# Half of a bias table loaded and half copied on chip, with the values' first piece moved ahead of it

**Profile.** One profiled execution on the slowest core, in us unless ns is written; L12 is line 12 of the kernel. 1 busy time (PEld: TensorE's weight loads), 2 busy tenths in 40 slices (PEclk: granted clock), 3 DMA queues, 4 the chain that ended last, 5 costly groups with the idle time before them and its releaser, 6 DMA issues.

```text
span 175.6 us, 2375 instructions; the slowest of 8 cores (170.0 to 175.6 us)
## 1 busy us (share of the span) xinstructions
PE 151.6 (86%) x880; PEld 112.1 (64%) x880; DVE 100.4 (57%) x165; ACT 62.1 (35%) x100; POOL 45.4 (26%) x47
## 2 busy tenths in 40 slices
PE   6976979899999999999109999889699999999950
PEld 4545768687888688536107878668488736556730
DVE  0067565756685677700046373999997960483074
ACT  2205255135541680004352336329052532133300
POOL 6504123022202202500064772906505000000000
PEclk9996999999999999999755999999999999999995
DMA  4999999996989999999999974594794999720001
GB/s 48 284 266 282 305 363 355 298 321 227 357 230 298 314 350 343 195 209 250 248 364 349 353 271 133 135 375 172 186 397 141 320 273 351 242 71 0 4 0 60
DMA packets 14116, 42.75 MB, mean 243 GB/s; under 512 B 2148, under 2 KB 2532, under 8 KB 14104
## 3 DMA queue, kind: packets, MB, share of 16 engines
q1 hardware_dynamic: 13380, 41.44, 75.8%
q10 hardware_dynamic: 724, 1.16, 2.9%
HBM read 42.29 MB, written 0.30 MB: 243 GB/s over the span
## 4 chain that ended last, share of the span: by engine, by line
PE 51%; DMA 21%; DVE 12%; issue 8%; SPq 4%; ACT 2%; DVEq 0%; ACTq 0%
DMA raw<-in_stream 15%; PE ps L941 8%; PE ps L858 7%; PE ps L859 6%; PE ps L860 6%; DMA before_kt<-in_stream 6%; PE ps L895 5%; SPq L375 3%; PE ps L1169 3%; PE ps L1070 3%; PE ps L1014 3%; DVE raw_lo L621 2%; PE ps L1031 2%; PE ps L891 2%; DVE lg L744 2%
## 5 line engine op out<-in xcount | busy, mean ns | idle before, releaser
L621 DVE TENSOR_TENSOR raw_lo<-raw,w_hi 128x1024 fp32r<-128x1024 f32 x10 | 17.9, 1788 | 24.2 <-ACT w_hi L485 24.2
L446 POOL TENSOR_TENSOR raw_lo<-raw,w_hi 128x1024 fp32r<-128x1024 f32 x8 | 19.8, 2479 | 36.7 <-ACT w_hi L485 36.7
L452 POOL TENSOR_TENSOR h_lo<-h_full,h_hi 128x512 fp32r<-128x512 f32 x8 | 11.9, 1494 | 41.2 <-ACT h_full L540 41.2
L485 ACT ACTIVATE w_hi<-raw 128x1024 fp32r<-128x1024 f32 x18 | 18.8, 1053 | 4.5 <-DMA raw<-in_stream 4.5
L494 ACT ACTIVATE lg<-lg,small 128x512 f32<-128x512 f32 x12 | 8.7, 724 | 31.2 <-DVE small L722 31.2
L858 PE MATMUL ps<-w_hi,h_hi 128*128 128x512 f32 x32 | 13.2, 413 | 3.1 <-DVE raw_lo L621 3.1
L941 PE MATMUL ps<-raw,ho 128*64 128x512 f32 x64 | 15.4, 603 | 0.0
L722 DVE CUSTOM_DVE_ANT_0 lg<-ps,tb 128x512 f32<-128x512 f32 x12 | 8.2, 686 | 12.5 <-PE ps L860 12.5
L895 PE MATMUL ps<-h_hi,w_hi 128*128 128x512 f32 x48 | 13.2, 414 | 0.0
L895 PE MATMUL ps<-h_lo,w_hi 128*128 128x512 f32 x48 | 13.2, 393 | 0.0
L859 PE MATMUL ps<-raw_lo,h_hi 128*128 128x512 f32 x32 | 13.0, 405 | 0.0
(11 more groups left out here) (192 smaller groups left out, 313.1 us busy)
## 6 DMA issues: line engine op xcount, KB each, us to landing
raw<-in_stream SPq DMA_DIRECT2D x62, 512.0 KB, 8.1
before_kt<-in_stream SPq DMA_DIRECT2D x5, 512.0 KB, 10.7
tb<-in_stream SPq DMA_DIRECT2D x3, 512.0 KB, 15.4
raw<-in_stream SPq DMA_DIRECT2D x6, 256.0 KB, 13.5
tb<-bias_rows SPq DMA_DIRECT2D x2, 512.0 KB, 12.8
tb<-bias_rows ACTq DMA_DIRECT2D x2, 512.0 KB, 17.0
before_kt<-in_stream SPq DMA_DIRECT2D x1, 256.0 KB, 10.8
tb<-in_stream SPq DMA_DIRECT2D x1, 256.0 KB, 14.0
```

The source lines that it names most:

```text
L446: nc.gpsimd.tensor_tensor(part(1, n), src, part(0, n).bitcast(F32), ALU.subtract).then_inc(lo_pool, 1)
L452: nc.gpsimd.tensor_tensor(hlv[:, k, :], h_full[:, SEQ * (k % 2):SEQ * (k % 2) + SEQ], hhv[:, k, :].bitcast(F32), ALU.subtract).then_inc(hl ...
L485: nc.scalar.activation(part(0, n), src, ACT.Copy).then_inc(hi_set, 1)
L621: nc.vector.tensor_tensor(part(1, n), src, part(0, n).bitcast(F32), ALU.subtract).then_inc(lo_dve, 1)
```

**Starting point.**

- time, median of 2 runs: 184.58 us (179.12 and 190.05)
- time of the profiled execution: 177.39 us
- its span on core 3: 175.6 us (170.0 to 175.6 over the cores)
- TensorE busy: 151.6 us, 86%
- VectorE / ScalarE / GpSimd busy: 57% / 35% / 26%
- moved by DMA: 42.75 MB, mean 243 GB/s
- bias rows: four DMAs of 512 KB: 12.8 us (SyncE's) and 17.0 us (ScalarE's) from issue to landing

**Task.**

```python
h = x * (1 + scl[:, None]) + shift[:, None]
qa, ka, va, za, qb, kvb, gb, zb = jnp.split(h @ w_in, IN_OFFSETS, axis=-1)
...
bias = bias_tbl[:, :, t5_bucket(dist * dist_scale)]
logits = jnp.where(mask, logits + bias[:, :, None], NEG)
...
kc = compress(k_c, cmp_pe[0], cmp_w1[0], cmp_w2[0])     # silu(blocks @ w1) @ w2
vc = compress(v_c, cmp_pe[1], cmp_w1[1], cmp_w2[1])
...
y = jnp.concatenate([o_a * jax.nn.silu(za), o_b * jax.nn.silu(zb)], axis=-1) @ w_out
return layer_norm(ALPHA * x + (1 + gate[:, None]) * y, ln_g, ln_b)
```

**Modification.** The DMAs now fill lanes 0 to 31 and 64 to 95 alone, each with 544 numbers per row instead of 512. Lanes 32 to 63 and 96 to 127 are copied from them, 32 numbers further on, by ScalarE and GpSimd. The four rows of the first eight units are loaded and copied first, the four of the dilated heads later, during unit 1 and behind. ScalarE issues all bias DMAs. In the stream a value piece stands ahead of the two compressor pieces of its group, and TensorE takes two halves of a value piece in even units and two compressor pieces in odd ones. The small `w2` is laid out per lane and loaded after the second compressor piece.

```diff
@@ -50,6 +50,8 @@
 
 Q_A, K_A, V_A, Z_A, Q_B, KV_B, G_B_COL, Z_B = 0, 512, 1024, 1536, 2048, 2560, 3328, 3352
 TROW = SEQ + OWN
+HALF_OWN = OWN // 2
+TW = SEQ + HALF_OWN
 PC = 1024
 NRAW = 12
 EARLY = 10
@@ -67,7 +69,7 @@
     STREAM += [(u, _k) for u in (("ash", "p1", "x", "asc") if _k else ("ash", "asc", "p1", "x"))]
 STREAM += [("ka", m) for m in range(2)] + [("q", k) for k in range(KT)]
 for _m in range(4):
-    STREAM += [("w1", 2 * _m), ("va", _m), ("w1", 2 * _m + 1)] + [("gate", g) for g in ((), (0, 1), (2, 3, 4), (5, 6, 7))[_m]]
+    STREAM += [("va", _m), ("w1", 2 * _m), ("w1", 2 * _m + 1)] + [("gate", g) for g in ((), (0, 1), (2, 3, 4), (5, 6, 7))[_m]]
 STREAM += [("z", k) for k in range(KT)] + [("wo", r) for r in range(KT)]
 PLACE = {u: n for n, u in enumerate(STREAM)}
 
@@ -138,7 +140,7 @@
 
         with nc.sbuf_tensor("before_tb", [P, (EARLY - IN_KT) * PC], F32R) as before_tb:
             pass
-        tb = sb("tb", PAIRS * SEQ)
+        tb = sb("tb", PAIRS * TW)
         qd_hi = sb("qd_hi", PAIRS * P, F32R)
         qd_lo = sb("qd_lo", PAIRS * P, F32R)
         bt = sb("bt", 16 * BW, F32R)
@@ -237,8 +239,8 @@
         small_in, c_in, own_in, gbw_sem, late_in = (sem(n) for n in ("small_in", "c_in", "own_in", "gbw_in", "late_in"))
         raw_in = [sem(f"raw_in{b}") for b in range(NRAW)]
         early_in = [sem(f"early_in{n}") for n in range(EARLY)]
-        row_out, t_in, w2_loaded, res_in, out_done = (
-            sem(n) for n in ("row_out", "t_in", "w2_loaded", "res_in", "out_done"))
+        row_out, t_in, t_act, t_pool, w2_loaded, res_in, out_done = (
+            sem(n) for n in ("row_out", "t_in", "t_act", "t_pool", "w2_loaded", "res_in", "out_done"))
         consts_set, pool_step, dve_step, act_step = (sem(n) for n in ("consts_set", "pool_step", "dve_step", "act_step"))
         c_mm, cb_set, row_mm, row_set = (sem(n) for n in ("c_mm", "cb_set", "row_mm", "row_set"))
         ada_set = sem("ada_set")
@@ -356,13 +358,21 @@
             if UNITS[n][0] == "a":
                 eng.wait_ge(pv_done, 1)
 
-        def bias_half(eng, half):
-
-            for n in range(IN_KT, EARLY):
-                raw_free(eng, n)
-            for h0, step, r0 in ((H_A + R_B * half, 1, 0), (half, 2, 4)):
-                src = bass.AP(rows.tensor, h0 * TROW, [[1, OWN], [step * TROW, 4], [1, SEQ]])
-                eng.dma_start(T[OWN * half:OWN * half + OWN, r0:r0 + 4, :], src).then_inc(t_in, 16)
+        def bias_rows(eng, late):
+
+            if not late:
+                eng.wait_ge(row_out, 16)
+                for n in range(IN_KT, EARLY):
+                    raw_free(eng, n)
+            for half in range(2):
+                h0, step, r0 = (half, 2, 4) if late else (H_A + R_B * half, 1, 0)
+                src = bass.AP(rows.tensor, h0 * TROW, [[1, HALF_OWN], [step * TROW, 4], [1, TW]])
+                eng.dma_start(T[OWN * half:OWN * half + HALF_OWN, r0:r0 + 4, :], src).then_inc(t_in, 16)
+
+        def lower_rows(half, late):
+
+            a, r0 = OWN * half, 4 * late
+            return (T[a + HALF_OWN:a + OWN, r0:r0 + 4, 0:SEQ], T[a:a + HALF_OWN, r0:r0 + 4, HALF_OWN:TW])
 
         block = ctx.enter_context(nc.Block())
 
@@ -387,11 +397,11 @@
                     sp.wait_ge(row_set, 1)
                     sp.dma_start(rows, trow).then_inc(row_out, 16)
 
-            sp.wait_ge(row_out, 16)
-            bias_half(sp, 0)
-            sp.dma_start(W2, w2_in.rearrange("v j p d -> p v j d")).then_inc(w2_loaded, 16)
-            for n in range(after_q, len(STREAM)):
+            load(after_q)
+            for n in range(after_q + 1, len(STREAM)):
                 load(n)
+                if n == PLACE["w1", 1]:
+                    sp.dma_start(w2[:, :], w2_in).then_inc(w2_loaded, 16)
                 if n == PLACE["z", 0]:
                     piece_used(sp, W1[3])
                     sp.dma_start(bg_row, bgate).then_inc(bg_in, 16)
@@ -462,16 +472,28 @@
                     ins = nc.gpsimd.tensor_tensor(dst[:, :, 1, :], src, dst[:, :, 0, :].bitcast(F32), ALU.subtract)
                 ins.then_inc(bts_set, 1)
 
+            def bias_copy(late):
+                pool.wait_ge(t_in, 32 * late + 32)
+                dst, src = lower_rows(1, late)
+                nc.gpsimd.tensor_copy(dst, src).then_inc(t_pool, 1)
+                pool.wait_ge(t_pool, late + 1)
+
             blocks_split(0)
+            pool.wait_ge(bts_set, 1)
+            bias_copy(0)
             split_lo(W1[0])
             split_lo(W1[1])
 
-            pool.wait_ge(t_in, 64)
+            pool.wait_ge(t_act, 1)
             pool.wait_ge(consts_set, 7)
             nc.gpsimd.tensor_copy(TC[:, :, 0:N_CMP], T[:, 0:R_B, CMP_LEN - 1:SEQ:CMP_STRIDE]).then_inc(tc_set, 1)
             split_lo(W1[2])
             blocks_split(1)
-            for n in W1[3:]:
+            for n in W1[3:6]:
+                split_lo(n)
+            lo_wait(pool, W1[5])
+            bias_copy(1)
+            for n in W1[6:]:
                 split_lo(n)
 
         @block.scalar
@@ -483,6 +505,11 @@
                 src = landed(act, SPLIT[n])
                 part_free(act, n)
                 nc.scalar.activation(part(0, n), src, ACT.Copy).then_inc(hi_set, 1)
+
+            def bias_copy(late):
+                act.wait_ge(t_in, 32 * late + 32)
+                dst, src = lower_rows(0, late)
+                nc.scalar.activation(dst, src, ACT.Copy).then_inc(t_act, 1)
 
             def exps(n):
                 act.wait_ge(lg_set, n + 1)
@@ -559,20 +586,19 @@
             keys_hi(3, 3, p1_done, 6)
             split_hi(KA[1])
             keys_hi(4, 4, ka_done, 1)
-            act.wait_ge(row_out, 16)
-            bias_half(act, 1)
+            bias_rows(act, 0)
+            split_hi(VA[0])
             queries_y()
             queries_hi(0)
             queries_hi(1)
-            split_hi(W1[0])
             keys_hi(5, 5, ka_done, 2)
-            split_hi(VA[0])
             act.wait_ge(gb_done, 1)
             nc.scalar.activation(eg, bank(OB_BANK, 0, 24), ACT.Exp, scale=-1.0).then_inc(gb_exp, 1)
+            bias_copy(0)
+            split_hi(W1[0])
             split_hi(W1[1])
 
-            hi_at = {0: (W1[2],), 1: (VA[1],), 2: (W1[3], W1[4]), 3: (VA[2],), 4: (W1[5], W1[6]), 5: (VA[3],),
-                     6: (W1[7],)}
+            hi_at = {0: (VA[1],), 1: (W1[2], W1[3]), 2: (VA[2],), 3: (W1[4], W1[5]), 4: (VA[3],), 5: (W1[6], W1[7])}
             for i in range(NU):
                 if i == 8:
                     hidden_rows()
@@ -589,6 +615,10 @@
                 evac(i - 2)
                 for n in hi_at.get(i, ()):
                     split_hi(n)
+                if i == 1:
+                    bias_rows(act, 1)
+                if i == 6:
+                    bias_copy(1)
 
             act.wait_ge(z_done, 1)
             nc.scalar.activation(yz, bank(Z_BANK), ACT.Copy).then_inc(yz_set, 1)
@@ -717,9 +747,10 @@
                     nc.vector.tensor_tensor(v3, v3, mnc.unsqueeze(2).to_broadcast([P, R_B, CW]), ALU.subtract)\
                         .then_inc(lg_set, 1)
                 else:
-                    if n == 0:
-                        dve.wait_ge(t_in, 64)
-                    nc.vector.tensor_tensor_reduce(out=lg[:, o:o + SEQ], in0=bank(S_BANK + n % 2), in1=T[:, r, :],
+                    if n in (0, 8):
+                        dve.wait_ge(t_act, n // 8 + 1)
+                        dve.wait_ge(t_pool, n // 8 + 1)
+                    nc.vector.tensor_tensor_reduce(out=lg[:, o:o + SEQ], in0=bank(S_BANK + n % 2), in1=T[:, r, 0:SEQ],
                                                    scale=1.0, scalar=3e38, op0=ALU.add, op1=ALU.min,
                                                    accum_out=mn[:, n:n + 1]).then_inc(lg_set, 1)
 
@@ -773,7 +804,7 @@
                     nc.vector.scalar_tensor_tensor(out=gacc[:, :], in0=src, scalar=c_col[:, m:m + 1], in1=gacc[:, :],
                                                    op0=ALU.mult, op1=ALU.add).then_inc(gate_used, 1)
 
-            lo_at = {1: (VA[1],), 3: (VA[2],), 5: (VA[3],)}
+            lo_at = {0: (VA[1],), 2: (VA[2],), 4: (VA[3],)}
             for i in range(NU):
                 logits(i)
                 if i >= 1:
@@ -1122,8 +1153,12 @@
 
             for i in range(NU):
                 scores(i)
-                if i < 8:
+                if i < 8 and i % 2 == 0:
                     project_va(i)
+                    turn(i - 2)
+                    project_va(i + 1)
+                elif i < 8:
+                    compress1(i - 1)
                     turn(i - 2)
                     compress1(i)
                 elif i == 8:
@@ -1269,7 +1304,7 @@
         "in_c": a["c"][0],
         "in_bgate": b_ada[None, 2 * D:],
         "in_gbw": np.ascontiguousarray(blocks(w_in[:, gate_cols])).reshape(P, KT * 24),
-        "in_w2": np.ascontiguousarray(a["cmp_w2"][0].reshape(2, 2, P, HD)),
```

(1 more changed line is left out.)

**Outcome.** Change in run time: -3.4%.

The changed kernel takes 172.33 us (median of 11 runs, 171.46 to 173.71), and the kernel before, on the same chip, 179.45 us (median of 10, 177.07 to 190.05). The ratio is 0.966, with a 95% interval of 0.961 to 0.971, or about 6 us less. The times are medians over all runs, while a ratio with an interval leaves out the runs that a lower clock of one die made longer, so it need not be the quotient of the two medians; on the chip of the last five runs nearly every run was of that kind, those of the kernel before among them, and medians are compared there without an interval.

The account below looks back on a forecast made before the run. It took TensorE's 8.13 us idle before the first scores, ended by late values, as the limit; 7.7 us from earlier scores plus 1.7 for the clock less 2 of costs gave 7.4 off 177.4, predicting 170.5 us, range 165 to 178.

Parts of the forecast that it names:

- The direction, the place and the sum: Whole kernel: faster by over 2% at chance 0.88, through TensorE's idle before the first scores; 7.4 us off 177.4.
- the idle of 8.13 us: TensorE between the small gate products and the first scores: scores start near 84.5 instead of 92.23, about 7.7 us gained.
- What held the scores back: Before the first scores: values' piece lands late, is rounded only at 88.85, so VectorE forms low queries at 91.27.
- The bytes: Loads ahead of the values: 2.1 MB bias and 0.5 MB piece removed, 0.59 MB beside; landing 9 us or more earlier.
- The clock: After the idle before the first scores: clock stays up, nine products at 0.43 us instead of 0.23 return about 1.7 us.
- The costs: Added copies on ScalarE and GpSimd, and VectorE's load: 2 us charged in all.
- the first copy: ScalarE's bias copy, estimated 2.1 us, makes compressor pieces ready near 92.5, just when the paired order asks; 1 us charged.
- 1 us for VectorE: VectorE nearly always busy from 110 to 130 us: another 1 us charged there.

Follow-up runs that it names:

- the last five runs: On one chip: changed kernel twice (0.969, 0.968), half table with piece rounded first (0.968), order alone (0.977), early rounding alone (183.12 us against 183.01).

**Why the prediction was right, and where it was wrong.**

The main cause of the 6 us: the values' first piece, the first 128 x 1024 block of the value weights, is on chip and also rounded and subtracted before the queries need ScalarE and VectorE. The first scores follow the first query product by 11.7 us on every core; before it was 16.4 to 19.7 us. Both conditions are needed. With the table halved but the rounding left behind the queries the kernel took 181.36 us against 180.98 before; with the rounding moved ahead but the table whole and ahead of the piece, 183.12 against 183.01. In this last kernel the four cores on which the piece was rounded by 10.7 us after the first query product started the scores after 13.4 to 16.9 us, and the four on which it came 14.6 us or more after it, after 20.8 to 23.4. With both, and the old stream and units, it took 176.49 against 182.34 (0.968), which is the whole change's ratio on that chip (0.969). So, once the table is halved, the new stream and the paired units are not needed.

**The direction, the place and the sum.** The forecast took the idle of 8.13 us before the first scores away and ended at 170.5 us; 172.33 was measured. On the profiled cores the scores start earlier by 19.7 - 11.7 = 8.0 us, counted from the first query product, where 7.7 was forecast. That holds for the one core that the forecast was read from. Over the eight cores the start was earlier by 4.7 to 8.0 us, 6.1 in the mean.

**What held the scores back: this step failed in part.** The forecast said that the late landing of the piece made the whole idle. On four of eight cores the piece was there in time, and the idle was 4.8 us all the same, for ScalarE took the queries out first and rounded the piece after them. With the table halved alone all eight cores had 4.5 to 4.8 us. So an estimated 3.3 of the 8.1 us came from the landing, and 4.8 from the order of ScalarE's program. The forecast got its number since the change moves both.

**The bytes.** The forecast had the piece land 9 us or more earlier. Its own bytes give less: two DMAs of 32 lanes x 4 rows x 544 numbers are 0.56 MB and not 0.59, and 2.6 MB less these, at 214 to 290 GB/s, are 7 to 9.5 us. Measured from the first query product the piece was rounded 16.6 us earlier (75.8 us, against 88.85 on a core that ran 3.6 us ahead), so this step was too small, and nothing hung on it. Not all the bytes saved were needed: from 80 to 86 us the DMA engines of the profiled core moved 30 GB/s, and with the piece first and the whole table behind it the kernel still took 0.977 to 0.981 of the time before.

**The clock: this term failed.** The forecast gave back 1.7 us for nine products at the granted clock of 0.50. With no idle the clock did stay at 1.00 there. But TensorE stood for 3.53 us in unit 3 of the attention loop, the clock was lower behind it, and six products took 0.43 us apiece, and not 0.23. From the first scores to those of unit 8, TensorE took 43.3 us before and 43.4 after, with a mean granted clock of 0.96 in both. What the loop gained, the clock at its head and two waits for VectorE of 1.45 and 1.64 us in units 4 and 6, it lost in unit 3. The forecast had neither these waits nor the new one.

**The costs: mis-sized and misplaced.** The forecast charged 1 us for the first copy and 1 us for VectorE. ScalarE's first copy delayed no product by more than 0.15 us on the profiled core. The cost came where none was charged: GpSimd ran the second compressor blocks (4.6 us) between two pieces that unit 3 now wants one after the other. Moving the blocks behind took the idle in unit 3 away and brought one of up to 3.9 us in unit 6, behind a VectorE slowed beside GpSimd; the kernel then took 175.32 us against 180.98, a ratio of 0.978. From the first scores of unit 8 to TensorE's last product the changed kernel needs 37.1 us where it was 35.5, and 1.4 of the 1.6 us are a wait for VectorE. With the old stream and units, the table halved and the piece rounded first this part took 35.5 to 35.7 us, so the new order costs these 1.6 us. The sum as measured on the two profiled cores is thus 8.0 at the start, less 0.1 up to unit 8 and 1.6 behind it, or 6.3 us. That the forecast 7.4 us came so near is in part luck, for the 1.7 us that it counted for the clock and the 2 us that it charged nearly cancel, and neither came about as it said.

**What stays open.** With the table whole the new order took 178.78 us, and the change 177.22 on the same chip, in runs that overlap. Two things differ in the traces. Two tiny operations of VectorE took 2.0 to 4.1 us together beside GpSimd on six of eight cores, and 0.4 in the changed kernel; on the two others the bias itself was late, by 1.3 and 1.8 us. Neither is shown to make the 1.6 us: on two cores whose first logits were 2.0 and 2.2 us late the loop to unit 8 was no longer than in the changed kernel.

**What to carry to other kernels.**

When an engine idles until a late load, look whether the load is also worked on late: the program order of the engine behind it can hold most of the wait, and then fewer bytes alone give nothing, and an earlier place in the program alone gives nothing either. Read the same wait on all cores before it is priced, since one core's 8.1 us was 4.8 on four of the eight. When work is paired up for one engine, check that the queues feeding it (here GpSimd's) put the pair side by side as well.

**What the runs showed of the hardware that was not expected.**

VectorE and GpSimd hold each other up by whole instructions. With the whole table and the new order, a TENSOR_SCALAR of 24 numbers per lane took 2.19 us beside GpSimd's subtractions of 2.4 us, and 0.17 us without them. It ended 0.04 us after the subtraction beside it (91.52 and 91.48 us), and one of 4 numbers 0.03 us after the next (93.87 and 93.84). VectorE's subtraction of a piece took 1.23 us alone and up to 3.41 us, and a scaling of 512 numbers 0.55 and up to 2.75 us. Operations that read an operand from PSUM kept their time in the same stretches (the logits 0.69 us, the copy of 512 numbers 0.68 us). The Trainium skill, "SBUF — State Buffer", section "Who interferes with whom", says that the two engines share a pair of ports under an exclusive lock, that VectorE contends for it with two inputs in SBUF or in a two-port mode, and that in the latter the engine that issues second is blocked for the other's whole instruction. The durations here agree with that: 2.19 us is close to one whole subtraction of GpSimd, however little VectorE has to do. So VectorE's small work is better placed where GpSimd is idle, which ScalarE's copy of 1.9 us, ahead of the roundings that GpSimd waits for, did here by accident.

Taking the copies out and loading whole rows, in two parts, gave nothing back: that kernel took 177.31 us against 180.98 before (0.980), and the change 0.966 to 0.969 of the time before on two other chips. Its DMA engines moved 14 GB/s on core 3 from 80 to 86 us, so the first part of the whole rows was through by then and its bytes held nothing up; what stood there instead were the tiny operations of VectorE, 4.0 us together beside GpSimd on all eight cores.
